# Skip sums and input projections moved among the output tiles of a hybrid encoder layer

## What was changed

In strips 5 to 7 the skip sum of output tile 0 is made between the second scan and the second turn, that of tile 1 inside the second turn, and those of tiles 2 and 3 behind the carry. The carry is made in two halves. TensorE does projections `u` 1 and 2 of the next strip between output tiles 1 and 2, and `u` 3 behind tile 3; before, they stood among the gate's tiles. In strip 4 one projection of strip 5 follows each output tile. Evictions and GELUs on ScalarE follow the new order, the GELUs wait for the carry, and the four `y32` buffers are laid out so that each lies over a part of `M` or `G` that is free by then.

```diff
--- before.py
+++ after.py
@@ -98,9 +98,9 @@
 for _m in range(4):
     ACC_SEQ += [(("proj", 5, n), "act") for n in FILL[_m]]
     ACC_SEQ += [(("pv", 4, _m, kv), "dve") for kv in range(2)]
-ACC_SEQ += [(("ssm", 4, c), "dve") for c in range(4)]
-ACC_SEQ += [(("proj", 5, n), "act") for n in (4, 5)] + [(("glu", 4, c), "act") for c in (0, 1)]
-ACC_SEQ += [(("proj", 5, 6), "act")] + [(("glu", 4, c), "act") for c in (2, 3)] + [(("proj", 5, 7), "act")]
+for _c in range(4):
+    ACC_SEQ += [(("ssm", 4, _c), "dve"), (("proj", 5, 4 + _c), "act")]
+ACC_SEQ += [(("glu", 4, c), "act") for c in range(4)]
 for _s in range(5, NSTRIP):
     for _m in range(4):
         if _s > 4:
@@ -112,13 +112,13 @@
         ACC_SEQ += [(("proj", _s + 1, n), "act") for n in Q_GROUPS + KV_GROUPS]
         ACC_SEQ += [(k, "act") for k in kvo_last(_s + 1)]
         ACC_SEQ += [(("proj", _s + 1, 0), "act")]
-    ACC_SEQ += [(("ssm", _s, c), "dve") for c in range(4)]
-    for _h in range(2):
-        if _s + 1 < NSTRIP:
-            ACC_SEQ += [(("proj", _s + 1, U_GROUPS[1 + _h]), "act")]
-        ACC_SEQ += [(("glu", _s, c), "act") for c in (2 * _h, 2 * _h + 1)]
+    ACC_SEQ += [(("ssm", _s, c), "dve") for c in (0, 1)]
     if _s + 1 < NSTRIP:
-        ACC_SEQ += [(("proj", _s + 1, U_GROUPS[3]), "act")]
+        ACC_SEQ += [(("proj", _s + 1, n), "act") for n in (1, 2)]
+    ACC_SEQ += [(("ssm", _s, c), "dve") for c in (2, 3)]
+    if _s + 1 < NSTRIP:
+        ACC_SEQ += [(("proj", _s + 1, 3), "act")]
+    ACC_SEQ += [(("glu", _s, c), "act") for c in range(4)]
 ACC_SEQ += [(("mix", SAMP, _m, h), "dve") for _m in range(2) for h in range(2)]
 ACC_AT = {k: n for n, (k, _) in enumerate(ACC_SEQ)}
 ACC_ENG = [e for _, e in ACC_SEQ]
@@ -315,7 +315,12 @@
         sg = [sb("sg%d" % i, [128, 512], BF16) for i in range(2)]
 
         with ExitStack() as skips:
-            y32 = [skips.enter_context(nc.sbuf_tensor("y32_%d" % i, [128, 512], F32)) for i in range(4)]
+            y32 = [None] * 4
+            for i, width in ((2, 512), (None, 32), (0, 512), (3, 512), (None, 16), (1, 512)):
+                part = skips.enter_context(nc.sbuf_tensor("y32_%s" % i if i is not None else "y32_pad%d" % width,
+                                                          [128, width], F32))
+                if i is not None:
+                    y32[i] = part
         hTb = sb("hTb", [128, KT, 512], BF16)
         sb("MG_rest", [128, 576], F32)
 
@@ -340,6 +345,7 @@
         acc_mm, acc_act, acc_dve = sem("pe_acc"), sem("act_acc"), sem("dve_acc")
         h_half = sem("dve_Hb_half")
         s_mm, s_fr, h_rdy, h_fin = sem("pe_S"), sem("dve_S_read"), sem("dve_Hb"), sem("dve_final_state")
+        c_rdy = sem("dve_carry")
         hh_mm, hh_fr = sem("pe_hist_half"), sem("dve_hist_half")
         d_tab, g_t3, hh_end = sem("dve_tables"), sem("pool_T3"), sem("dve_history")
         at_sc, at_ex = sem("pe_scores"), sem("act_exp")
@@ -743,9 +749,9 @@
                                            in_=Atok[P % 2][:, t4].rearrange("p a b -> p (a b)"), identity=identb[:])
                     ins.then_inc(tp_mm, 1)
 
-                def ssm_out(s):
+                def ssm_out(s, cts=range(4)):
                     W, nch = WID[s], WID[s] // T
-                    for ct in range(4):
+                    for ct in cts:
                         bank = take_acc(("ssm", s, ct))
                         uv = stacked(s)
                         for d in range(T):
@@ -883,12 +889,11 @@
                 proj(4, (7, 8, 9))
                 states_turning(4, 5)
                 attention(NPREV)
-                ssm_out(NPREV)
-                proj(5, (4, 5))
+                for ct in range(4):
+                    ssm_out(NPREV, (ct,))
+                    proj(5, (4 + ct,))
                 glu(NPREV, 0)
-                proj(5, (6,))
                 glu(NPREV, 1)
-                proj(5, (7,))
                 for s in range(NPREV + 1, NSTRIP):
                     attention(s)
                     states(s, (0,))
@@ -903,15 +908,16 @@
                         proj(s + 1, U_GROUPS[:1])
                     else:
                         transposes("h", s - 1)
-                    ssm_out(s)
+                    ssm_out(s, (0, 1))
+                    if s + 1 < NSTRIP:
+                        proj(s + 1, (1, 2))
+                    ssm_out(s, (2, 3))
+                    if s + 1 < NSTRIP:
+                        proj(s + 1, (3,))
                     for half in range(2):
-                        if s + 1 < NSTRIP:
-                            proj(s + 1, U_GROUPS[1 + half:2 + half])
-                        else:
+                        if s == SAMP:
                             ffn_early(0, half)
                         glu(s, half)
-                    if s + 1 < NSTRIP:
-                        proj(s + 1, U_GROUPS[3:])
                 ffn_early(1, 0)
                 ffn_early(1, 1)
                 for m in range(TILES[SAMP]):
@@ -1039,11 +1045,11 @@
                     act.copy(out=catT[:, 0:4, m * 128:(m + 1) * 128],
                              in_=bank[:, 0:512].rearrange("p (a b) -> p a b", b=128)).then_inc(tp_ev, 1)
 
-                def gelus(s):
+                def gelus(s, cts=range(4)):
                     o, W = s - NPREV, WID[s]
                     if o >= 1:
                         act.wait_ge(cat_d, 4 * o)
-                    for ct in range(4):
+                    for ct in cts:
                         act.wait_ge(acc_dve, ACC_FREE[ACC_AT[("ssm", s, ct)]])
                         act.activation(out=yg[:, ct, 0:W].rearrange("p (b r i) -> p b r i", r=T, i=T),
                                        in_=y32[ct][:, 0:W].rearrange("p (r b i) -> p b r i", r=T, i=T),
@@ -1123,13 +1129,11 @@
                 ev_proj(5, 9)
                 ev_attn(4, 2)
                 ev_attn(4, 3)
-                gelus(4)
-                ev_proj(5, 4)
-                ev_proj(5, 5)
+                for ct in range(4):
+                    ev_proj(5, 4 + ct)
+                    gelus(4, (ct,))
                 sigmoids(4, 0)
-                ev_proj(5, 6)
                 sigmoids(4, 1)
-                ev_proj(5, 7)
                 for s in range(NPREV + 1, NSTRIP):
                     exps(s, 0)
                     exps(s, 1)
@@ -1161,13 +1165,16 @@
                     else:
                         ln1(s - 1, range(4))
                         ev_tT("h", s - 1)
-                    gelus(s)
-                    for half in range(2):
-                        if s + 1 < NSTRIP:
-                            ev_proj(s + 1, 1 + half)
-                        sigmoids(s, half)
+                    if s + 1 < NSTRIP:
+                        ev_proj(s + 1, 1)
+                        ev_proj(s + 1, 2)
+                    act.wait_ge(c_rdy, 2 * min(s + 1 - NPREV, SAMP - NPREV))
+                    gelus(s, (0, 1, 2))
                     if s + 1 < NSTRIP:
                         ev_proj(s + 1, 3)
+                    gelus(s, (3,))
+                    sigmoids(s, 0)
+                    sigmoids(s, 1)
                 ln1(SAMP, range(2))
                 ev_tT("h", SAMP)
 
@@ -1410,6 +1417,8 @@
                     js = slice(8 * half, 8 * half + 8)
                     for comp in range(2):
                         tt(mslot(M, comp)[:, js], mslot(G, comp)[:, js], cosT[:, js], ALU.mult)
+                    if s > NPREV and half == 1:
+                        y_skip(s, (1,))
                     own.settle()
                     for comp in range(2):
                         tt(mslot(G, comp)[:, js], mslot(G, comp)[:, js], sinT[:, js], ALU.mult)
@@ -1425,13 +1434,22 @@
                             ins.then_inc(h_rdy if half else h_half, 1)
                     own.settle()
 
-                def carry(s):
-
-                    dv.wait_ge(h_half, s - NPREV + 1)
-                    dv.wait_ge(h_rdy, s - NPREV + 1)
+                def carry(s, half):
+
+                    js = slice(8 * half, 8 * half + 8)
+                    dv.wait_ge(h_rdy if half else h_half, s - NPREV + 1)
                     for comp, op in ((0, ALU.subtract), (1, ALU.add)):
-                        tt(Hc[:, comp], mslot(M, comp)[:, :, NC], mslot(G, 1 - comp)[:, :, NC], op)
-                    own.settle()
+                        ins = dv.tensor_tensor(out=Hc[:, comp, js], in0=mslot(M, comp)[:, js, NC],
+                                               in1=mslot(G, 1 - comp)[:, js, NC], op=op)
+                        if half:
+                            ins.then_inc(c_rdy, 1)
+                        else:
+                            own.did(ins)
+                    own.settle()
+                    if half:
+                        dv.wait_ge(c_rdy, 2 * (s - NPREV + 1))
+                    else:
+                        return
                     if s == SAMP - 1:
                         own.did(dv.tensor_copy(out=Hp[:, 0], in_=Hc[:, 0]))
```

(21 more changed lines are left out.)

## What the kernel has to compute

```python
def trunk_layer(x, attn, h0_re, h0_im, w_in, ...):
    proj = x @ w_in
    q, k, v, u = jnp.split(proj, [PROJ_Q, PROJ_Q + PROJ_KV, PROJ_Q + 2 * PROJ_KV], axis=-1)
    a, new_k, new_v = attn(q, k, v)
    s, new_re, new_im = s5_mixer(u, h0_re, h0_im, ...)
    mix = jnp.concatenate([a, s], axis=-1) @ w_out
    h = layer_norm(DN_ALPHA * x + mix, ln1_g, ln1_b)
    g, up = jnp.split(h @ w_gate_up, 2, axis=-1)
    y = layer_norm(DN_ALPHA * h + (jax.nn.silu(g) * up) @ w_down, ln2_g, ln2_b)

def s5_mixer(u, h0_re, h0_im, ...):
    # h[t] = a h[t-1] + B u[t], complex, diagonal (associative scan over t)
    y = einsum(hr, c_re) - einsum(hi, c_im) + d_skip * u
    y = gelu(y)
    y = y * sigmoid(y @ w_glu + b_glu)
    return y, hr[:, -1], hi[:, -1]
```

## Where the time went without the edit

| | before |
|---|---|
| time, median of 3 runs | 1057.66 us |
| profiled execution: its own time | 1063.18 us |
| profiled execution: span of the slowest core (core 4) | 1061.6 us |
| spans of the 8 cores | 1050.0 to 1061.6 us |
| TensorE (PE) busy | 873.0 us, 82% |
| VectorE (DVE) busy | 541.9 us, 51% |
| ScalarE (ACT) busy | 370.5 us, 35% |
| GpSimd (POOL) busy | 351.9 us, 33% |
| mean granted TensorE clock, median of each die | 0.927 and 0.908 of full speed |

### One profiled run, no edit

One profiled execution on the slowest core, in us unless ns is written; L12 is line 12 of the kernel. 1 busy time (PEld: TensorE's weight loads), 2 busy tenths in 40 slices (PEclk: granted clock), 3 DMA queues, 4 the chain that ended last, 5 costly groups with the idle time before them and its releaser, 6 DMA issues. The chain is left out here.

```text
span 1061.6 us, 20298 instructions; the slowest of 8 cores (1050.0 to 1061.6 us)
## 1 busy us (share of the span) xinstructions
PE 873.0 (82%) x7400; PEld 488.9 (46%) x7400; DVE 541.9 (51%) x967; ACT 370.5 (35%) x590; POOL 351.9 (33%) x303
## 2 busy tenths in 40 slices
PE   1557786588788777565869999999999999999997
PEld 1234443334434435433436665445556445666543
DVE  7989795455856837637312232542223363223255
ACT  5556336344456457244241231211122112113120
POOL 2589121380272361451400023431005142002243
PEclk9968897678779889787879999999999999999999
DMA  9773707921804404107569994219865315866021
GB/s 239 170 169 84 139 21 156 183 43 79 200 21 147 113 26 144 63 26 228 154 139 238 236 201 81 80 59 205 156 101 92 72 74 140 157 101 100 6 75 80
DMA packets 52592, 127.30 MB, mean 120 GB/s; under 512 B 9360, under 2 KB 25488, under 8 KB 52496
## 3 DMA queue, kind: packets, MB, share of 16 engines
q0 software_dynamic: 16592, 45.91, 27.7%
q1 hardware_dynamic: 35904, 80.09, 22.8%
HBM read 143.10 MB, written 30.10 MB: 163 GB/s over the span
## 5 line engine op out<-in xcount | busy, mean ns | idle before, releaser
L1914 PE MATMUL BIG<-d_hT,d_wgu 128*128 128x256 bf16 (+1 forms) x1376 | 233.0, 328 | 6.7 <-DVE d_actT L2017 6.7
L1914 PEld LDWEIGHTS BIG<-d_hT,d_wgu 128*128 128x128 bf16 x1376 | 135.4, 98 | 97.3 <-issue 8.0
L1926 PE MATMUL d_down<-d_wdn,d_actT 128*128 128x512 bf16 x792 | 171.4, 379 | 0.0
L2017 DVE TENSOR_TENSOR d_actT<-BIG,d_sgq 128x512 bf16<-128x512 f32 (+1 forms) x88 | 49.0, 558 | 169.7 <-PE BIG L1914 157.4
L1926 PEld LDWEIGHTS d_down<-d_wdn,d_actT 128*128 128x128 bf16 x792 | 77.5, 98 | 92.8
L1914 PE MATMUL ACC<-d_hT,d_wgu 128*128 128x256 bf16 (+1 forms) x688 | 118.0, 325 | 0.5 <-DVE d_actT L2017 0.5
L2042 POOL DMA_DIRECT2D d_wgu<-w_gate_up x62 | 33.0, 533 | 255.7 <-PE BIG L1914 167.3
L1945 ACT ACTIVATE d_sgq<-BIG 128x512 bf16<-128x512 f32 (+1 forms) x88 | 43.0, 490 | 169.1 <-PE BIG L1914 161.5
L580 PE MATMUL ACC<-tT,w_inb 128*128 128x512 bf16 (+1 forms) x288 | 80.2, 437 | 22.1 <-ACT tT L960 8.0
L1914 PEld LDWEIGHTS ACC<-d_hT,d_wgu 128*128 128x128 bf16 x688 | 67.2, 98 | 44.8 <-issue 1.0
L562 PE MATMUL TP<-identb,xb 128*128 128x128 bf16 x416 | 39.8, 258 | 57.3 <-ACT xb L931 38.4
(11 more groups left out here) (208 smaller groups left out, 1306.9 us busy)
## 6 DMA issues: line engine op xcount, KB each, us to landing
d_wgu<-w_gate_up POOLq DMA_DIRECT2D x66, 512.0 KB, 7.1
z_sc<-xr SPq DMA_DIRECT2D x18, 512.0 KB, 4.7
d_r1q<-z_sc SPq DMA_DIRECT2D x18, 512.0 KB, 12.5
xt<-xprev SPq DMA_DIRECT2D x16, 512.0 KB, 9.2
xt<-xmain SPq DMA_DIRECT2D x16, 512.0 KB, 7.0
xr<-xmain SPq DMA_DIRECT2D x16, 512.0 KB, 11.6
y_main<-d_yo SPq DMA_DIRECT2D x16, 512.0 KB, 2.6
wdn_bf<-w_down POOLq DMA_DIRECT2D x11, 512.0 KB, 11.5
```

What stands on the lines that cost most here:

```text
L1914: ins = pe.matmul(gu_bank(u, g)[:, 0:cn], lhsT=wgu[b][:, kt, g * 128:(g + 1) * 128], rhs=hT[p % 2][:, kt, c0:c0 + cn], start=kt == 0, stop ...
L1926: ins = pe.matmul(dnb[h][:], lhsT=actT[:, j, n * 128:(n + 1) * 128], rhs=wdn[:, j, h * 512:(h + 1) * 512], start=j == 0, stop=j == NJ - 1)
L2017: dv.tensor_tensor(out=actT[:, j, c0:c0 + cn], in0=gu_bank(u, 1)[:, 0:cn], in1=sgq[u % 2][:, 0:cn], op=ALU.mult).then_inc(am, 1)
```

## Timing with the edit

Run time went up by 0.91%.

The kernel with the change takes 1066.1 us (median of 4 runs, 1065.7 to 1067.96) against 1056.93 us for the kernel before (4 runs, 1055.6 to 1058.02). The ratio is 1.0091, interval 1.0073 to 1.0109: about 9.6 us slower. The forecast was 1058.0 us, no change, range 1053.0 to 1062.5.

The account below looks back on a forecast made before the run. The prediction took GpSimd's 26 us behind the second Hb to bound strips 5 to 7. It summed 4.5 + 0.5 - 5.0 = 0, with 0.3 us more for TensorE's clock: 1058.0 us, no change, range 1053.0 to 1062.5.

Parts of the forecast that it names:

- GpSimd sets the pace in strips 5 to 7: Strips 5 to 7: GpSimd works 26.0 us from the second Hb, VectorE waits 6.89 us for it; TensorE doesn't set the pace.
- that delay: Strips 5 to 7: skip sums ahead of the second Hb start GpSimd 1.4 to 1.5 us later, adding 4.5 us.
- a late tile: Strips 5 to 7: a second output tile late when its skip sum is due, adding 0.5 us.
- the gain in strip 4: Strip 4: projections hide most of 11 us of TensorE pauses, GpSimd then binds; gives back 5.4 us, 5 counted.
- The price of TensorE's lower clock: TensorE: a lower clock after longer waits, adding 0.3 us.
- its way to faster: Behind the mix sum: earlier projections also shorten that stretch, about 1053 us; faster by over 0.2% had chance 0.34.

## Review

### Why the prediction was wrong

- The prediction held that GpSimd sets the pace in strips 5 to 7, and not TensorE. That was right. GpSimd starts its residual rows at the second half of Hb (the state that VectorE writes in two halves) and needs 26 us; from second Hb to the first mix sum (VectorE's addition of a mix tile to its residual row) it is 28.5 and 28.0 us behind strips 5 and 6 with the change, 28.7 and 28.0 before. What the change brought forward on TensorE ended as a longer wait of VectorE for GpSimd, 11.76 us instead of 6.89 in the strip behind strip 6.
- **The main cause of the loss** is the delay of the second half of Hb. From its first half it takes 8.4, 9.9 and 8.3 us in strips 5, 6 and 7 where it took 6.5: 7.0 of the 8.5 us by which the mean span of the eight cores grew. With only VectorE's order changed (skip sums of tiles 0 and 1 ahead of the second Hb, carry in halves, and what goes with them: the buffers' new layout and the GELUs' wait for the carry) the kernel took 1065.92 us, ratio 1.0076 to the kernel before, as much as with the whole change (1066.1 us, 1.0091). With the sum of tile 1 alone put back behind the carry it took 1061.68 us, ratio 1.0025; the stretches were then 7.8, 8.4 and 7.8 us.
- I had priced that delay at 5.0 us: 4.5 us for the skip sums' own 1.41 us in three strips, and 0.5 us for a late tile. It is 7.0. The sums themselves cost 1.2 us a strip; the rest was missing or too small. The carry's first half also stands ahead of the second Hb now, 0.6 us a strip: with both skip sums put back behind the carry (1062.88 us, ratio 1.0042) the stretch measured 7.1 us and not 6.5. And in strip 6 VectorE, whose queue is in order, waits for tiles 0 and 1, which come late because TensorE pauses inside them (2.65 and 1.84 us on the slowest core): 1.7 us in all on the mean of eight cores, 1.73 us for the sum of tile 1 alone on the slowest. Such pauses stood in the trace before; there, behind the carry, the sums of tiles 0 and 1 ran back to back without a wait for TensorE.
- **The step that failed most** is the gain in strip 4. The prediction said that in strip 4 TensorE is late, that projections between the output tiles hide most of 11 us of pauses, and that GpSimd then binds and the mix sums come 5 us sooner. The pauses did shrink, from 10.8 to 4.9 us a core (mean of eight). The first mix sum didn't come sooner: 32.8 us behind the second Hb, 32.2 before. Nor did GpSimd bind: its rows ended 26.5 us behind the second Hb, and on every core VectorE then waited 2.2 to 3.8 us for TensorE's mix. With strip 4 put back to its old order the kernel took 1065.41 us (ratio 1.0059) against 1066.1 (1.0091), so nothing was gained there. A tile and a projection in turn take the two banks in turn, so all four tiles use the same bank, and tile 1 has to wait for the skip sum of tile 0 (2.99 us); and the four projections had filled gaps around the gate's tiles, which are now waits (1.56 and 1.62 us on the gate). In all, TensorE's waits of over 0.5 us for other engines grew from 2.2 to 8.1 us (mean of eight), as much as its pauses shrank. I counted the pauses that the move hides and not the waits that it makes and that the moved work had been hiding.
- I had also read the time to be won there from the slowest core alone. On it the first mix sum came 33.8 us behind the second Hb of strip 4 (235.1 less 201.3), on the median core of the kernel before 31.8 us. So some 2 of the 5 us were not there to be won on most cores.
- The price of TensorE's lower clock was put at 0.3 us and is about 2 us in strip 8. TensorE finishes its first mix tile early and then waits until GpSimd, which is now later, has cleared the probability buffers. On the mean of eight cores this wait ends 29.0 us behind the second Hb of strip 7 (29.1 before), and from its end to the last mix it takes 57.0 us instead of 54.9; the granted clock of the 9 us behind it is 0.69 of full speed, 0.93 before (there three of the eight cores had already waited 6.2 us). On core 6 of the kernel after it stood still for 8.76 us, and the next transposes and mix tile ran slow (start us, busy us, instruction [idle before]):

```profile
463.95 0.61 PE L713 MATMUL BIG<-qT,kT 64*128 64x512 bf16 x2 [8.76 <-ACT PT L1029]
465.51 1.89 PE L568 MATMUL TP<-identb,xb 128*128 128x128 bf16 x16
467.62 4.56 PE L797 MATMUL ACC<-w_outb,catT 128*128 128x512 bf16 x15 [0.22 <-issue]
```

Core 6 of the kernel before, where the wait was 2.20 us:

```profile
458.36 0.39 PE L707 MATMUL BIG<-qT,kT 64*128 64x512 bf16 x2 [2.20 <-ACT PT L1023]
459.37 1.07 PE L562 MATMUL TP<-identb,xb 128*128 128x128 bf16 x16
460.98 3.40 PE L791 MATMUL ACC<-w_outb,catT 128*128 128x512 bf16 x15 [0.54 <-DVE Atok L1518]
```

Sixteen transposes take 1.89 us instead of 1.07, fifteen products of the mix 4.56 instead of 3.40. The granted clock of the stretch behind the wait is 0.69 of full speed against 1.00:

```profile
465.00:473.00 8.00, 7.33 (x69) 4.30 (x65) 2.75 (x8) 3.70 (x6) 0.00 (x0) 0.69 0.01 3
```
```profile
459.30:465.60 6.30, 5.20 (x72) 3.06 (x65) 2.73 (x8) 3.82 (x6) 0.00 (x0) 1.00 0.11 23
```

(busy time and instructions of TensorE, its weight loads, VectorE, ScalarE and GpSimd, then the granted clock, the DMA share and GB/s). The first lies between the two levels of 1.2 and 2.4 GHz, as the clock changes inside it: it is 0.50 from 463.9 to 467 us and 1.00 from 470 us on. The Trainium skill, TensorE: Matmul & The Clock Gate, section "What's actually happening", tells that a monitor of recent activity sets the clock to one of these levels; the rows agree. With the skip sum of tile 1 put back behind the carry, TensorE had work until later, its wait was at most 2.4 us, the clock behind it 1.00, and second Hb to last mix took 83.8 us, as before the change (84.0).

- One thing went the way that the prediction had named as its way to faster: the stretches from the first mix sum to the rotation of the state shrank, but only by 1.3 us in three strips together. No run isolates what shortened them.

- Open is 1.0 us behind the first sum of the last mix, nearly all in the feed-forward (521.5 us, before 520.5). In the experiments that part measured 520.4 to 521.2, and I didn't isolate it. Where TensorE's pauses inside the output tiles come from was not tested either; the trace names no releaser for them.

### What to carry to other kernels

Before moving work ahead of an event, ask which engine waits for that event longest: here 26 us of GpSimd hang on the second Hb, so each microsecond put ahead of it is paid in every one of these strips, and what it releases on TensorE earns little behind the same wait. An instruction moved forward in an in-order queue brings its own wait with it, so price it by when its input arrives and not by its length. When filler work is moved into one gap, price also the gap that it leaves, and how it shares two alternating banks; and read such gaps over all cores, not on the slowest alone.

### What the runs showed of the hardware

VectorE's products of two SBUF operands (128x520 f32) took 3.26 to 4.17 us a pair beside GpSimd's elementwise rows, and 1.29 to 1.31 us without them, more than twice as long; GpSimd's row that met the scan took 2.96 us instead of 1.21. I had expected some hindrance and not that it would cost the kernel before 4.8 us in each of strips 6 and 7. TensorE paused for 10.8 us a core inside the small output tiles of strip 4 when they ran in a row, and for 4.9 us with a projection between them, with no releaser shown in either case.
